# 8 MB transfers of w_mlp1 to two homes in a mixture-of-experts block

## What was changed

w_mlp1 is laid over the partitions in rows of 64 KB instead of 32 KB (W1_ROWS 8 instead of 4). For experts 10 to 27 w1 is one transfer of 8 MB, to units 0 to 7 for even experts and to units 12 to 19 for odd ones; w2 stays one transfer of 4 MB to units 8 to 11. The order of the transfers stays w1, w2, w1, w2. The router gets its weights and its transposes in the plain split of D (a step of 1), with gains of its own. The last four experts keep their transfers, and share one signal per unit between them.

```diff
-W1_ROWS, W2_ROWS = 4, 8
+W1_ROWS, W2_ROWS = 8, 8
...
-MAIN = ((0, 4, W1_HOME), (4, 4, W1_HOME + 4), (8, 4, W2_HOME))
+W1_HOMES = (W1_HOME, SLAB)
+MAIN_TO = EXPERTS - 4
...
-            with sp.Fori(PLACED + 1, EXPERTS - 1 - IN_PAIRS) as e:
-                for n, (k, count, unit) in enumerate(MAIN):
-                    sp.wait_ge(units_used, e * UNITS + (k + count - UNITS))
-                    load(sp, e, k, count, unit).then_inc(main_in[n], 16)
+            with sp.Fori(1, (MAIN_TO - PLACED) // 2) as i:
+                for odd in range(2):
+                    sp.wait_ge(units_used, i * (2 * UNITS) + used_by(PLACED + odd - 2, U1 - 1))
+                    load(sp, i * 2 + (PLACED + odd), 0, U1, W1_HOMES[odd]).then_inc(w1_in[odd], 16)
+                    sp.wait_ge(units_used, i * (2 * UNITS) + used_by(PLACED + odd - 1, UNITS - 1))
+                    load(sp, i * 2 + (PLACED + odd), U1, U2, W2_HOME).then_inc(w2_in, 16)
...
-                load(sp, e, k, count, k).then_inc(end_in[e, k] if (e, k) in end_in else main_in[k // 4], 16)
+                load(sp, e, k, count, k).then_inc(end_in[k], 16)
...
-                    last = turn(ps[:, n, c * P:(c + 1) * P], x[:, n // 2, chunk_cols(k)])
+                    last = turn(ps[:, n, c * P:(c + 1) * P], x[:, n // 2, k * P:(k + 1) * P])
...
-                    pe.wait_ge(h_split, 7 + half)
+                    pe.wait_ge(h_split, 8)
...
-                    pe.wait_ge(h_low, 3 + half)
+                    pe.wait_ge(h_low, 4)
...
-                    elif k % W1_ROWS == 0:
-                        pe.wait_ge(main_in[k // W1_ROWS], n * 16 + (16 - 16 * PLACED))
+                    elif arrived and k == 0:
+                        pe.wait_ge(*arrived)
```

More of the change, by code:

```diff
@@ L65, in laid_out @@
                inputs["diff_subln_g"][0].reshape(1, P).T, inputs["sgu_b"][0].reshape(GROUPS, P).T,
-               inputs["ffn_norm_g"][0].reshape(permuted).transpose(1, 0, 2).reshape(P, KC)]
+               inputs["ffn_norm_g"][0].reshape(permuted).transpose(1, 0, 2).reshape(P, KC),
+               inputs["ffn_norm_g"][0].reshape(KC, P).T]
     arrays = dict(
@@ L75, in laid_out @@
         lam_rows=np.concatenate([inputs[name].reshape(1, QK) for name in ("lambda_q1", "lambda_k1", "lambda_q2", "lambda_k2")]),
-        router_w=inputs["router_w"][0].reshape(permuted + (EXPERTS,)).transpose(1, 0, 2, 3).reshape(P, KC, EXPERTS))
+        router_w=by_partition(inputs["router_w"][0]))
     return {name: np.ascontiguousarray(v) for name, v in arrays.items()}
 W1_HOME, W2_HOME, SLAB, ATTN, H, SINGLE, TEMPS = 0, 8, 12, 18, 20, 21, RING
-MAIN = ((0, 4, W1_HOME), (4, 4, W1_HOME + 4), (8, 4, W2_HOME))
+W1_HOMES = (W1_HOME, SLAB)
+MAIN_TO = EXPERTS - 4
 def placement():
@@ L214, in hybrid_block_kernel @@
         b1_parts = sb("b1_parts", [3 * EXPERTS, 2 * D], bf16)
-        vec_cols = sb("vec_cols", [P, 25])
-        mix_g, ffn_g = vec_cols[:, 0:8], vec_cols[:, 17:25]
+        vec_cols = sb("vec_cols", [P, 33])
+        mix_g, ffn_g, router_g = vec_cols[:, 0:8], vec_cols[:, 17:25], vec_cols[:, 25:33]
         gmlp_g, subln_g, sgu_b = vec_cols[:, 8:12], vec_cols[:, 12:13], vec_cols[:, 13:17]
@@ L272, in hybrid_block_kernel @@
         unit_in = [sem(f"unit_in{unit}") for unit in range(RING + 1)]
-        main_in = [sem(f"main_in{n}") for n in range(len(MAIN))]
+        w1_in = [sem(f"w1_in{n}") for n in range(2)]
+        w2_in, extra_in = sem("w2_in"), [sem(f"extra_in{n}") for n in range(2)]
         PAIRS = tuple((k, 2) for k in range(0, UNITS, 2))
         FINE = ((0, 2), (2, 2), (4, 1), (5, 1), (6, 1), (7, 1), (8, 2), (10, 1), (11, 1))
-        IN_PAIRS = 3
+        IN_PAIRS = EXPERTS - 1 - MAIN_TO
         END = [(e,) + job for e in range(EXPERTS - 1 - IN_PAIRS, EXPERTS) for job in (FINE if e == EXPERTS - 1 else PAIRS)]
-        end_in = {job[:2]: sem(f"end_in{job[0]}_{job[1]}") for job in END if job[1] not in (0, 4, 8)}
+        end_in = {k: sem(f"end_in{k}") for k in sorted({job[1] for job in END})}
+        end_jobs = {(e, k): 16 * sum(1 for e2, k2, _ in END if k2 == k and e2 <= e) for e, k, _ in END}
         dve_step, act_step, pool_step = sem("dve_step"), sem("act_step"), sem("pool_step")
@@ L409, in _ @@
                 load_placed(sp, piece, count, unit)
-            for n, (k, count, unit) in enumerate(MAIN):
-                sp.wait_ge(units_used, max(last_in[unit + i] for i in range(count)) + 1)
-                load(sp, PLACED, k, count, unit).then_inc(main_in[n], 16)
-            with sp.Fori(PLACED + 1, EXPERTS - 1 - IN_PAIRS) as e:
-                for n, (k, count, unit) in enumerate(MAIN):
-                    sp.wait_ge(units_used, e * UNITS + (k + count - UNITS))
-                    load(sp, e, k, count, unit).then_inc(main_in[n], 16)
+            for e in (PLACED, PLACED + 1):
+                home_e = W1_HOMES[e - PLACED]
+                sp.wait_ge(units_used, max(last_in[home_e + i] for i in range(U1)) + 1)
+                load(sp, e, 0, U1, home_e).then_inc(w1_in[e - PLACED], 16)
+                sp.wait_ge(units_used, max([last_in[W2_HOME + i] + 1 for i in range(U2)] + [(e - PLACED) * used_by(e - 1, UNITS - 1)]))
+                load(sp, e, U1, U2, W2_HOME).then_inc(w2_in, 16)
+            with sp.Fori(1, (MAIN_TO - PLACED) // 2) as i:
[4 more added lines that the diff above has]
+                    load(sp, i * 2 + (PLACED + odd), U1, U2, W2_HOME).then_inc(w2_in, 16)
             for e, k, count in END:
                 sp.wait_ge(units_used, used_by(e - 1, k + count - 1))
-                load(sp, e, k, count, k).then_inc(end_in[e, k] if (e, k) in end_in else main_in[k // 4], 16)
+                load(sp, e, k, count, k).then_inc(end_in[k], 16)
             sp.wait_ge(jobs_ready, 1)
@@ L427, in _ @@
                         e = sp.value_load(job_i[0:1, 0, ds(j, 1)], min_val=0, max_val=EXPERTS - 1)
-                        for n, (k, count, unit) in enumerate(MAIN):
-                            sp.wait_ge(units_used, j * UNITS + used_by(EXPERTS - 1, k + count - 1))
-                            load(sp, e, k, count, unit).then_inc(main_in[n], 16)
+                        sp.wait_ge(units_used, j * UNITS + used_by(EXPERTS - 1, U1 - 1))
+                        load(sp, e, 0, U1, W1_HOME).then_inc(extra_in[0], 16)
+                        sp.wait_ge(units_used, j * UNITS + used_by(EXPERTS - 1, UNITS - 1))
+                        load(sp, e, U1, U2, W2_HOME).then_inc(extra_in[1], 16)
             for t in range(TT):
@@ L832, in features @@
                 dve.wait_ge(x2_turned, n + 1)
-                turned_out(n, 4 * (n % 2), n // 2, ffn_g[:, 4 * (n % 2):4 * (n % 2) + 4]).then_inc(x2_feat, 1)
+                turned_out(n, 4 * (n % 2), n // 2, router_g[:, 4 * (n % 2):4 * (n % 2) + 4]).then_inc(x2_feat, 1)
             def choose(t):
@@ L1262, in first_gather, with up @@
                 last.then_inc(gather_done, 1)
-            def up(n):
+            def up(n, base=W1_HOME, arrived=None):
                 for k in range(U1):
@@ L1268, in up @@
                         pe.wait_ge(gathered_ready, 2 * n + 2 * k // U1 + 1)
-                    unit = W1_HOME + k
+                    unit = base + k
                     if isinstance(n, int) and n < PLACED:
@@ L1273, in up @@
                             pe.wait_ge(arrival, value)
-                    elif k % W1_ROWS == 0:
-                        pe.wait_ge(main_in[k // W1_ROWS], n * 16 + (16 - 16 * PLACED))
-                    elif isinstance(n, int) and (n, k) in end_in:
-                        pe.wait_ge(end_in[n, k], 16)
+                    elif arrived and k == 0:
+                        pe.wait_ge(*arrived)
+                    elif isinstance(n, int) and (n, k) in end_jobs:
+                        pe.wait_ge(end_in[k], end_jobs[n, k])
                     weights = temps if unit == TEMPS else units(unit)
@@ L1283, in up, with down @@
                     last.then_inc(units_used, 1)
-            def down(n):
+            def down(n, arrived=None):
                 pe.wait_ge(act_t_ready, n + 1)
@@ L1293, in down @@
                             pe.wait_ge(arrival, value)
[L1294 to L1297, removed]
+                    elif arrived and c == 0:
+                        pe.wait_ge(*arrived)
+                    elif isinstance(n, int) and c % 2 == 0 and (n, U1 + c // 2) in end_jobs:
+                        pe.wait_ge(end_in[U1 + c // 2], end_jobs[n, U1 + c // 2])
                     i, j2, b = c // 4, c // 2 % 2, c % 2
@@ L1331, in combine, with main_pass @@
                             ins.then_inc(done, 1)
-            def main_pass(e, first=False, last=False):
+            def main_pass(e, first=False, last=False, base=W1_HOME, w1_arrived=None, w2_arrived=None):
                 if not first:
                     up_bias(e)
-                up(e)
+                up(e, base, w1_arrived)
                 if isinstance(e, int) and e == 1:
@@ L1350, in main_pass @@
                     keep_warm(2, 6)
```

(20 more changed lines are left out.)

## What the kernel has to compute

```python
h = rms_norm(x, mix_norm_g);  proj = h @ w_in            # 1024 x 2560
g_out = rms_norm(gmlp_sgu(gelu(z), ...), gmlp_out_g)     # 4 groups
d_out = diff_attention(q, k, v, rel_bias_table, ...)     # 4 heads
x = x + concat(g_out, d_out) @ w_out
h = rms_norm(x, ffn_norm_g)
logits = h @ router_w + router_b                         # 32 experts, top 4, softmax gates
for e in range(32):                                      # the tokens of expert e
    a = h[tok] @ w1[e] + b1[e]                           # w1: 1024 x 2048
    glu, lin = min(a[:, ::2], 7), clip(a[:, 1::2], -7, 7)
    y[tok] += (glu * sigmoid(1.702 * glu) * (lin + 1) @ w2[e] + b2[e]) * gate
y = rms_norm(x + y, final_norm_g)
```

## The kernel as it stood

| what | value |
| --- | --- |
| measured time, median of 3 | 1038.66 us |
| profiled execution, own time | 1039.33 us |
| its span in the profile | 1037.6 us |
| TensorE matmuls busy | 964.5 us, 93% |
| up product, 2040 matmul records | 460.8 us busy, 35.8 us idle before them, 35.2 of it on transfers into the ring |
| down product, 1024 matmul records | 226.8 us busy, 21.3 us idle before them |
| gather, 1488 matmul records | 55.3 us busy |
| weight transfers into the ring | 67 of 4096 KB, 35 of 2048 KB, 45 of 1024 KB |
| bytes moved | 423.86 MB, 409 GB/s over the span |
| granted TensorE clock, mean | 0.982 |

### Profiler output for the unedited kernel

One profiled execution on the slowest core, in us unless ns is written; L12 is line 12 of the kernel. 1 busy time (PEld: TensorE's weight loads), 2 busy tenths in 40 slices (PEclk: granted clock), 3 DMA queues, 4 the chain that ended last, 5 costly groups with the idle time before them and its releaser, 6 DMA issues.

```text
span 1037.6 us, 13335 instructions
## 1 busy us (share of the span) xinstructions
PE 964.5 (93%) x5672; PEld 401.5 (39%) x5672; DVE 206.7 (20%) x595; ACT 155.1 (15%) x270; POOL 24.3 (2%) x24
## 2 busy tenths in 40 slices
PE   8999999999999999889899898898989999899896
PEld 6655533333333333323333333333333333333332
DVE  2082532111111111101111111110111111111012
ACT  2051411111111111101111101011111011111113
POOL 0600000000000000000000000000000000000000
PEclk9999899999999999999999999999999999999999
DMA  9997589999999999999999999999999999999994
GB/s 342 370 425 326 203 337 402 424 427 428 428 431 431 430 431 433 428 435 432 431 432 432 431 431 433 431 432 432 431 433 430 424 433 428 427 429 428 426 424 179
DMA packets 26096, 423.86 MB, mean 409 GB/s; under 512 B 3153, under 2 KB 4050, under 8 KB 6002
## 3 DMA queue, kind: packets, MB, share of 16 engines
q1 hardware_dynamic: 24962, 422.08, 96.2%
q10 hardware_dynamic: 1104, 1.32, 0.4%
HBM read 422.34 MB, written 1.05 MB: 408 GB/s over the span
## 4 chain that ended last, share of the span: by engine, by line
PE 57%; DMA 39%; DVE 1%; ACT 1%; issue 1%; SPq 0%; DVEq 0%; ACTq 0%
DMA ring<-in_w_mlp 38%; PE ps L1281 31%; PE ps L1300 10%; PE ps L1068 3%; PE ps L1144 3%; PE ps L1328 2%; PE ps L1231 2%; PE ps L1024 1%; PE ps L1058 1%; PE ps L1128 1%; DMA ring<-in_w_in 1%; ACT v_sb L614 1%; PE ps L1049 1%; PE ps L1167 1%; PE ps L1222 0%
## 5 line engine op out<-in xcount | busy, mean ns | idle before, releaser
L1281 PE MATMUL ps<-ring,v_sb 128*64 128x512 f32 x2040 | 460.8, 607 | 35.8 <-DMA ring<-in_w_mlp 35.2
L1281 PEld LDWEIGHTS ps<-ring,v_sb 128*64 128x64 f32 x2040 | 152.7, 140 | 327.0 <-issue 310.3
L1300 PE MATMUL ps<-ring,v_sb 128*64 128x512 f32 x1024 | 226.8, 595 | 21.3 <-ACT v_sb L614 21.3
L962 DVE COPY pick_now<-pick 96x64 bf16 (+1 forms) x31 | 5.9, 191 | 683.9 <-PE ps L1281 683.9
L1300 PEld LDWEIGHTS ps<-ring,v_sb 128*64 128x64 f32 x1024 | 70.6, 137 | 156.9 <-issue 128.0
L610 ACT ACTIVATE feat_t<-feat_t 128x512 f32<-128x512 f32 x32 | 20.2, 630 | 474.9 <-DVE feat_t L908 474.9
L1328 PE MATMUL ps<-y_sb,scatter 64*128 64x512 f32 x256 | 63.6, 615 | 0.3 <-issue 0.3
L1231 PEld LDWEIGHTS ps<-hot,spare 128*128 128x128 bf16 x1488 | 52.0, 118 | 23.6 <-issue 23.6
L1231 PE MATMUL ps<-hot,spare 128*128 128x64 bf16 x1488 | 55.3, 198 | 0.0
L616 ACT ACTIVATE y_sb<-ps 128x512 f32<-128x512 f32 x32 | 19.1, 597 | 230.0 <-PE ps L1300 230.0
L610 ACT ACT_TABLE_LOAD x32 | 41.1, 1283 | 8.1 <-DVE n_extra L950 7.5
(11 more groups left out here) (192 smaller groups left out, 417.1 us busy)
## 6 DMA issues: line engine op xcount, KB each, us to landing
ring<-in_w_mlp SPq DMA_DIRECT2D x67, 4096.0 KB, 20.4
ring<-in_w_mlp SPq DMA_DIRECT2D x35, 2048.0 KB, 19.8
ring<-in_w_mlp SPq DMA_DIRECT2D x45, 1024.0 KB, 13.2
ring<-in_w_in SPq DMA_DIRECT2D x4, 2048.0 KB, 17.0
ring<-in_w_out_heads SPq DMA_DIRECT2D x1, 2048.0 KB, 23.5
ring<-in_w_out_gate SPq DMA_DIRECT2D x2, 1024.0 KB, 9.1
ring<-in_w_in SPq DMA_DIRECT2D x1, 1024.0 KB, 10.4
x_sb<-in_x SPq DMA_DIRECT2D x2, 512.0 KB, 10.8
```

The costliest lines, as they stand in the source:

```text
L1281: last = mm(up_ps[64 * j:64 * j + 64, i, :], gathered_t[:, k, :], up_cols(weights, i, j), start=False, stop=(k == U1 - 1))
L1300: last = mm(y_ps[64 * j:64 * j + 64, :], act_t[:, 2 * i + b, 64 * j2:64 * j2 + 64], units(unit)[:, at + 512 * j:at + 512 * j + 512], start ...
```

## Measured

Run time went up by 3.3%.

The change makes the kernel slower: 1074.29 us (median of four runs, 1070.57 to 1077.99) against 1039.95 us for the kernel before, ratio 1.0329, 95% interval 1.0285 to 1.0373. The profiled execution is the longest of the four, 1077.99 us, and its span is 1076.1 us.

What follows compares the result with a forecast made beforehand. The prediction took the DMA transfers to bound the kernel, so rate and new queue gaps count: 1038.7 us, minus 2 for rate, plus 1 for gaps, given as 1037.5 us, range 1033.5 to 1046.

Steps and rivals of the forecast that it cites:

- The transfers bound the kernel, and work moved on TensorE costs nothing until the queue runs dry.: From 550 to 600 us DMA engines always busy, 431 GB/s; TensorE needs 26.3 us an expert, its data 29.15.
- 64 KB pieces win about 0.6% of the rate, 2 us.: Two thirds of the bytes of 18 experts, 350 us: doubling the piece again wins 0.6%, 2 us gained.
- Between the issue of w2 and the end of the data in the queue about 1 us is left, the queue is dry for a few tenths, 1 us in all.: At w2's issue after the down product: margin about 1 us, queue possibly dry; 0 to 6 us lost, likeliest 1.
- the slow clock: Up product after a wait: half took 8.8 us instead of 6.9; at every expert, this leaves about 1 us margin.
- the end of a transfer: Small transfer, issue to landing: 2.7 us, 0.6 of it data, so about 2 of w1's remaining 3 us are needed.
- The gather at a step of eight might read at half the speed, and then the kernel takes 1048 us.: Gather, 1.72 us for 48 products: reads twice as long would lose about 0.5 us per expert over 18, 1048 us.
- The router's split and the shared signals are worth under 1 us.: Router's split and shared signals: outside the transfer bound, worth under 1 us.

## Review

### Why the prediction was wrong

It said within 0.5% (1037.5 us, at most 1046); measured were 1074.29 us, 3.3% slower. The main cause: the next w2 is issued only when the whole down product is done, with w1 of the expert after behind it, and the transfers before it do not last that long, so the queue runs dry. With half of w2 let go 3.5 us earlier the changed kernel took 1058.78 us instead of 1074.29. Point by point:

- *The transfers bound the kernel, and work moved on TensorE costs nothing until the queue runs dry.* Right, and it is the key to the result. The queue ran dry, for 32 us in all, and in the same execution the data ended 38.6 us late.
- *64 KB pieces win about 0.6% of the rate, 2 us.* The size was about right: the median packet of 64 KB took 2418 ns, two of 32 KB take 2426 to 2432 ns, so 0.3 to 0.6%, 1 to 2 us. The loss hides it.
- *Between the issue of w2 and the end of the data in the queue about 1 us is left, the queue is dry for a few tenths, 1 us in all.* This is the step that failed. With 8 MB transfers to two homes and the gather as fast as before, the kernel took 1057.93 us against 1039.70, 18.2 us more. The first fault is in the sum itself. The forecast had 26.3 us of work for an expert, 1.9 us for an up product at the slow clock and 2 us for what a transfer needs beside its data. Together they are 30.2 us against 29.15 us of data, so by its own terms the queue is dry for about 1 us at each such expert; only with one of the last two terms left out is 1 us to spare. The second fault is the size of the slow clock, read from half an up product. Now the whole up product follows one long wait (about 4 us with TensorE idle), at a granted clock of 0.50 (1.2 GHz) in its first microseconds, and before the six steady gaps it took 15.5 to 16.9 us instead of 13.8, 2.5 us more on average. The third is the end of a transfer, and there the forecast was right at most experts: 0.7 us from the end of most of the data to the product and 1.0 us from the issue to the first packet, 1.7 together. At some experts one DMA engine ended about 1.5 us behind the others, and then it is 3.1 us. The largest of the steady gaps is such a one: from the up product's start to the issue of the next w2 it is 28.6 us, 3.1 + 28.6 are 31.7 us against 29.15 us of data, and the queue stood still for 2.5 us. The six gaps are 0.5 to 2.5 us.
- *The gather at a step of eight might read at half the speed, and then the kernel takes 1048 us.* It was named as the way to slower, and the gather did go from 1.72 to 3.01 us. But its price was mis-sized too, at 0.5 us for each of 18 experts. With the old transfers the slow gather alone cost 6.7 us (1046.38), lost in the first 460 us and not after. Together with the new transfers it is 16.4 us on top of the scheme's 18.2. The profiled executions of these two kernels end 19.5 us apart in their data: 11 us are lost before 160 MB are in, most of them in gaps of 4.7 and 3.9 us that the kernel with the fast gather has not, and 8.4 us after, where the added 1.3 us lengthen the steady gaps: one of 4.4 us was measured where the fast gather had 2.5.
- *The router's split and the shared signals are worth under 1 us.* No run separates them; with both in place, the gather fast and rows of 32 KB, the data is 0.3 us early at 160 MB.

The main cause once more, in full: the issue of the next w2 waits for the whole down product, and w1 of the expert after stands behind it in the same queue. All that the DMA engines have in the meantime is the rest of one w1, and TensorE begins an expert only when its w1 has landed whole. In the kernel before, half of the next w1 could be issued after half of the up product and the other half after all of it, and the up product began with 4 MB. The test is to bring w2 in two halves and let go of the first 3.5 us earlier: 1057.93 became 1046.70 us with the gather at a step of four, and 1074.29 became 1058.78 us with it at a step of eight. In the steady stretch between 200 and 340 MB the first of these pairs lost 0.3 us instead of 9.1, the second 0.3 instead of 13.6. The up product after the long wait still ran slow in part of the experts there, so the slow clock costs time mainly where the issue hangs on the end of the down product. There it has a real share: with w2 whole, the gather at a step of four and small products in the wait the up product took 13.9 us again, and the same stretch lost 4.5 us instead of 9.1, though the kernel as a whole was hardly faster (1054.77 us instead of 1057.93).

The second cause is the gather at a step of eight, 6.7 us alone and 16 us where the margin is gone. The two together lose more than their sum, 34.3 against 18.2 + 6.7. The likely reason, not tested by itself, is that each eats from one slack of about 3 us.

The Trainium skill's "DMA: Bandwidth & Descriptors" (Anatomy of one DMA) gives a fixed cost of about 2.0 us to a transfer that GpSimd issues, and says that most of it is the receipt after the last byte. These transfers are SyncE's, and in their traces that part is smaller: the product that waits starts 0.4 to 0.6 us after the very last packet. The 2.1 us between most of the data and the product, at the largest gap, are for the rest one late engine, and 1.0 us more lies ahead of the first packet.

On the gather: the weight loads of 128 bf16 columns took 98 ns at a step of one, 118 ns at a step of four and 169 ns at a step of eight, and a group of 48 products 1.51, 1.72 and 3.01 us. The Trainium skill's "SBUF — State Buffer" (Door 1: The DMA port swizzle) has SBUF in lines of 16 bytes, with two hits wanted in each for full bandwidth. A step of eight bf16 is one hit in a line, a step of four is two, and the traces agree that the large loss is at the step of eight, though the step of four already takes 118 ns instead of 98. The same passage counts a step of eight bf16 among the free ones, and there the measurement decides: it is not free.

What stays open: what the slow clock is worth over the whole kernel, since filling the wait costs time of its own; why one DMA engine ends late at some experts; and what the rest of the loss in the kernel with w2 in halves and the slow gather is made of. That kernel took 1058.78 us, 8 us above the top of the expected range, and lost 9.6 us before 160 MB and 3.7 us after the last byte.

### What to carry to other kernels

When a queue of transfers is the bound, ask of every issue what it waits for and how much data is left in the queue at that moment; the margin has to pay for the landing of the last transfer (its slowest engine counts), all work of the engine up to the release, a slow clock after the wait, and the way to the first new packet. Add these terms up in one line, since each may fit by itself where the sum does not. Here two buffers for w1 did not help, because the single one of w2 stood between them in the in-order queue; the larger transfers wait for more space at once, and the 0.3 to 0.6% that they won in rate, 1 to 2 us, is less than one gap of 2.5 us. And a change of a layout for the sake of the transfers changes the step at which the other reader reads: look up that reader's time in the profile, even where it is not on the path today.

### What the runs showed of the hardware

- Under full load, 0.4 to 0.6 us from the last packet of an 8 MB transfer to the start of the product that waits for it, and 1.0 us from an issue into an empty queue to its first packets.
- Of 18 transfers of 8 MB in the changed kernel, eight had a DMA engine that ended 1.5 us or more behind the middle one of the 16, the other ten one that ended 0.2 to 0.6 us behind. The landing is the last engine's.
- Weight loads of bf16 at a step of 16 bytes: 169 ns instead of 118 at 8 bytes and 98 without a step; 48 products with them 3.01 us instead of 1.72 and 1.51.
- Writing 128x512 bf16 at a step of 256 bytes: 2.7 us on ScalarE instead of 0.6 to 0.7; on VectorE, with one operand read at that step too, 2.5 us instead of 0.68.
- Transfers of 32 KB and of 64 KB to a partition go as packets of that size, at 1213 to 1216 and at 2418 ns a packet.
- After 3.9 us without work the granted clock was 0.50 (1.2 GHz) over the first 4 us of the up product, and an up product after such a wait took up to 3.2 us more than 13.7 us; with small products in the wait it took 13.9.
